# Distributing memory, query and gate weight pieces differently over the attention units of a hybrid encoder block

### Which function is being tuned?

```python
h = rmsnorm(x, g_mix_pre[l])
z = h @ w_in[l]
(fq, fk, fv, flog, sq, sk, sv, mq, glog) = jnp.split(z, split_idx, axis=-1)
y_fox = fox_attention(fq, fk, fv, logf) @ w_o_fox[l]      # 8 heads x 64, forget bias, causal
y_swa = swa_sink_attention(q_s, k_s, v_s, sinks[l]) @ w_o_swa[l]   # 8 query heads, 2 kv heads
mem_n = rmsnorm(mem, g_mem[l])
y_mem = memory_cross_attention(mq, mem_n, w_mem_kv[l]) @ w_o_mem[l]  # 4 heads x 128, 256 tokens
gates = jax.nn.sigmoid(glog + b_branch[l]).reshape(b, s, N_BRANCH, D_MODEL)
merged = gates[:, :, 0] * y_fox + gates[:, :, 1] * y_swa + gates[:, :, 2] * y_mem
x = x + rmsnorm(merged @ w_out[l], g_mix_post[l])
h = rmsnorm(x, g_ffn_pre[l])
a, c = jnp.split(h @ w_ffn_in[l], 2, axis=-1)
x = x + rmsnorm((jax.nn.silu(a) * c) @ w_ffn_out[l], g_ffn_post[l])
```

### What does the change do?

The table below shows which pieces each unit gets; the numbers are pieces.

| | unit 0 | 1 | 2 | 3 | 4 | 5 | 6 | 7 | 8 | 9 | 10 | behind |
|---|---|---|---|---|---|---|---|---|---|---|---|---|
| before | sq 4 | memk 1 | memk 1 | memk 1 | memk 1 | memv 2 | memv 1 | memv 1 | mq 4 | gate 0 | gate 1 | gates 2 to 5 |
| after | sq 4 | memk 2 | memk 2 | memv 2 | memv 2 | mq 4 | gate 0 | gate 1 | gate 2 | gate 3 | gate 4 | gate 5 |

A gate has four pieces. The order of the pieces in memory is the same. The projection of the first branch (`wo(0, 0)`) now stands ahead of the outputs of unit 10, and the sigmoids run in the order 0, 2, 4, 1, 3, 5. The transposes of the memory queries stand ahead of the pieces of unit 9.

```diff
-KEYS_FROM = (25, 26, 29, 30, 33, 34, 38, 39)
-HEADS_FROM = (61, 62, 63, 64, 65, 66)
-TAIL_FROM = (47, 48)
+KEYS_FROM = (24, 28, 31, 34, 37, 40, 45, 50)
+HEADS_FROM = (72, 73, 74, 75, 76, 77)
+TAIL_FROM = (58, 59)
...
+GATED = (0, 2, 4, 1, 3, 5)
...
-        for u, pieces in enumerate([sq, *memk, memv[0] + memv[1], memv[2], memv[3], mq, gates[0]]):
-            if u == 8:
+        for u, pieces in enumerate([sq, memk[0] + memk[1], memk[2] + memk[3], memv[0] + memv[1], memv[2] + memv[3],
+                                    mq, *gates[:5]]):
+            if u == 5:
                 self.add("gate_room")
             self.slot(u, pieces)
-        self.slot(10, gates[1])
         self.add("sigmoid", 0)
-        self.put_all(gates[2][:2])
-        self.add("sigmoid", 1)
+        self.put_all(gates[5][:2])
         self.outputs(9)
         self.unit_turns(10)
-        self.put_all(gates[2][2:] + gates[3][:1])
+        self.add("sigmoid", 2)
+        self.put_all(gates[5][2:])
         self.add("out_split", 1)
-        self.put(gates[3][1])
-        self.add("sigmoid", 2)
-        self.put_all(gates[3][2:])
+        wo = lambda b, h: self.pieces_of("wo", ("wo", b, h), 2, lambda g, w: [("merge", b, h, g, w)])
+        self.put_all(wo(0, 0))
         self.outputs(10)
         self.add("attention_read")
-        self.put_all(gates[4][:2])
-        self.add("sigmoid", 3)
-        self.put_all(gates[4][2:] + gates[5][:1])
         self.add("sigmoid", 4)
-        self.put_all(gates[5][1:])
-        self.add("sigmoid", 5)
-        wo = lambda b, h: self.pieces_of("wo", ("wo", b, h), 2, lambda g, w: [("merge", b, h, g, w)])
-        self.put_all(wo(0, 0) + wo(1, 0))
+        self.put_all(wo(1, 0))
+        for n in (1, 3, 5):
+            self.add("sigmoid", n)
         self.put_all(wo(2, 0))
...
         if u == 9:
             self.add("fox_read")
+            self.turn("mq")
...
-            if (u, n) == (9, 1):
-                self.turn("mq")
...
-                dve.wait_ge(gated, 2 * b + h + 1)
+                dve.wait_ge(gated, GATED.index(2 * b + h) + 1)
```

### Where does the old version spend its time?

The page is one execution under the profiler, slowest core; times in us unless marked ns, Lnnn a source line. Parts: engine busy times, 40 slices in busy tenths (PEclk is TensorE's granted clock), DMA queues, the critical chain, the costliest instruction groups (busy, mean ns, idle before and its releaser), DMA issues.

```text
span 389.6 us, 4847 instructions; the slowest of 8 cores (387.8 to 389.6 us)
## 1 busy us (share of the span) xinstructions
PE 363.7 (93%) x1734; PEld 292.9 (75%) x1734; DVE 301.3 (77%) x357; ACT 257.4 (66%) x364; POOL 54.9 (14%) x57
## 2 busy tenths in 40 slices
PE   6899999999998889999989999988779999999993
PEld 6688778888888679988867788766658888888872
DVE  3667524756777877877799999799869998899892
ACT  2587424746545767768866998576668767777771
POOL 2489200000050440000223000000210000000001
PEclk9899999999999989999999999999989999999998
DMA  8999510930341785356459999999999999999921
GB/s 229 334 322 334 181 56 0 294 85 0 108 163 54 216 274 186 136 177 223 140 144 336 176 270 294 290 338 341 331 309 323 339 332 336 299 337 342 324 100 54
DMA packets 25544, 88.91 MB, mean 228 GB/s; under 512 B 2984, under 2 KB 3240, under 8 KB 25512
## 3 DMA queue, kind: packets, MB, share of 16 engines
q1 hardware_dynamic: 23616, 84.42, 67.6%
q10 hardware_dynamic: 1904, 4.18, 4.1%
HBM read 88.06 MB, written 0.52 MB: 227 GB/s over the span
## 4 chain that ended last, share of the span: by engine, by line
PE 43%; DVE 29%; DMA 12%; ACT 8%; issue 6%; ACTq 0%; SPq 0%; DVEq 0%; POOLq 0%; POOL 0%
DVE w_lo L973 12%; DMA raw<-in_weights 8%; DMA raw_keys<-in_weights 5%; PE acc L1426 5%; PE acc L1432 5%; PE acc L387 5%; PE acc L389 5%; PE acc L388 5%; PE acc L1429 5%; PE turn_ps L1498 2%; DVE fk L1049 2%; ACT fk L829 2%; ACT w_hi L744 2%; PE wide L1408 2%; PE wide L1414 2%
## 5 line engine op out<-in xcount | busy, mean ns | idle before, releaser
L973 DVE TENSOR_TENSOR w_lo<-raw,w_hi 128x1024 fp32r<-128x1024 f32 x54 | 67.3, 1263 | 13.8 <-ACT w_hi L744 13.4
L973 DVE TENSOR_TENSOR w_lo<-raw_keys,w_hi 128x1024 fp32r<-128x1024 f32 x49 | 60.3, 1251 | 4.2 <-ACT w_hi L744 3.5
L744 ACT ACTIVATE w_hi<-raw 128x1024 fp32r<-128x1024 f32 x56 | 57.6, 1055 | 5.7 <-DMA raw<-in_weights 5.3
L744 ACT ACTIVATE w_hi<-raw_keys 128x1024 fp32r<-128x1024 f32 x50 | 51.6, 1055 | 3.0 <-DMA raw_keys<-in_weights 2.4
L387 PE MATMUL acc<-w_hi,xg 128*128 128x512 f32 (+1 forms) x80 | 30.8, 385 | 4.2 <-DVE w_lo L973 4.2
L389 PE MATMUL acc<-w_hi,xg 128*128 128x512 f32 (+1 forms) x80 | 30.5, 381 | 0.0
L388 PE MATMUL acc<-w_lo,xg 128*128 128x512 f32 (+1 forms) x80 | 30.4, 380 | 0.0
L973 DVE TENSOR_TENSOR w_lo<-raw_heads,w_hi 128x1024 fp32r<-128x1024 f32 x24 | 28.2, 1219 | 1.6 <-ACT w_hi L744 1.1
L1426 PE MATMUL acc<-w_hi,hT_hi 128*128 128x512 f32 x88 | 29.2, 413 | 0.0
L1432 PE MATMUL acc<-w_lo,hT_hi 128*128 128x512 f32 x88 | 28.1, 401 | 0.0
L1254 POOL TENSOR_SCALAR stat<-stat 128x1 f32<-128x1 f32 x3 | 2.9, 979 | 168.3 <-ACT merged L967 90.1
(11 more groups left out here) (229 smaller groups left out, 851.0 us busy)
## 6 DMA issues: line engine op xcount, KB each, us to landing
raw<-in_weights SPq DMA_DIRECT2D x56, 512.0 KB, 7.1
raw_keys<-in_weights SPq DMA_DIRECT2D x50, 512.0 KB, 18.6
raw_heads<-in_weights SPq DMA_DIRECT2D x24, 512.0 KB, 19.2
raw_tail<-in_weights SPq DMA_DIRECT2D x10, 512.0 KB, 19.1
raw<-in_x_rows SPq DMA_DIRECT2D x8, 512.0 KB, 12.9
x_in<-in_x_blocks SPq DMA_DIRECT2D x6, 512.0 KB, 12.4
gate_bias<-in_b_branch ACTq DMA_DIRECT2D x6, 256.0 KB, 11.1
x_in<-in_x_blocks SPq DMA_DIRECT2D x4, 256.0 KB, 9.0
```

The source lines that it names most:

```text
L744: act.activation(out, in_, ACT.Copy).then_inc(signal, 1)
L973: dve.tensor_tensor(out, whole, f32(high), ALU.subtract).then_inc(signal, 1)
```

### What were the times without the change?

| what | value |
|---|---|
| device time, median of 3 | 394.19 us (390.65 to 395.44) |
| profiled execution: its own time, its span | 391.46 us, 389.6 us |
| TensorE, VectorE, ScalarE busy in the span | 93%, 77%, 66% |
| DMA, mean rate over the span | 228 GB/s |
| low part of a piece, VectorE, mean | 1,263 ns |
| high part of a piece, ScalarE, mean | 1,055 ns |
| forty slices of the span, DMA share in tenths | 8999510930341785356459999999999999999921 |

### What did the forecast say?

The prediction took TensorE to pace units 1 to 7 and the feed-forward part, VectorE the later units. Terms +18, -17 and -1.5 us gave about zero to one microsecond saved: 393 us, range 388 to 398.

### Faster or slower?

The edit cost 1.3% of the run time.

The kernel after takes 398.6 us (median of four runs, 397.7 to 399.6) against 394.25 us before (median of four), a ratio of 1.0131 with a 95% interval of 1.0087 to 1.0176: about 5 us slower. The times are medians of all runs of a kernel, but in some runs the cores of one die or of both show a lower clock and take longer, so the ratios, and for one kernel the readings of the trace, leave those out.

What follows compares the result with a forecast made beforehand.

Steps and rivals of the forecast that it cites:

- no change: Whole kernel: time within 2% of before, chance 0.80; faster by over 2% had 0.12, slower by over 2% 0.08.
- The sum of moved work: Units 1 to 7 go from 46 to 64 us, 18 more; the VectorE-bound stretch behind the scores loses 17 us.
- TensorE's price of a unit: Interleaved units: 3.45 us without pieces, about 2.75 per memory piece, 1.4 per query or gate piece; about 9.0 when full.
- the three late units stay as they are: The three late attention units, paced by VectorE at about 11 us each, were taken as unchanged, adding nothing to the sum.
- The wait that the chain shows as a transfer should ease: A 21.86 us weight transfer in the chain: weights consumed earlier should ease it, counted as 1.5 us saved.
- The other side: Three four-piece forgetting-branch units run at 11 us as queues of nearly full engines wait, adding 5 us: 399 us.

### Why the prediction missed

I forecast 393 us, 388 to 398, no change; the kernel took 398.6 us, 1.31% more than before (0.87% to 1.76%) and just above the range.

**The main cause.** The change is slower because it makes TensorE wait for a VectorE that is behind. In the kernel after, transposes wait 5.2 us in unit 9 for VectorE's low part of the memory queries, with 1.9 us more at the lower clock behind it, and 3.3 us in unit 2 for the low part of the window keys. Moving twelve pieces into earlier units is by itself worth nothing that can be measured. With the query transposes put back, the memory pieces dealt one, two, two and three, the 2 MB of rows and gains loaded later and GpSimd's three pieces moved along, the gate pieces are where the change put them, and the kernel takes 0.9989 of the time before (0.9926 to 1.0051). Taking back the last of these edits, GpSimd's pieces left where their numbers fell, gave 1.0031 (0.9983 to 1.0080). From there, the query transposes ahead again gave 1.0083, two memory pieces in unit 1 again gave 1.0066, the early loads again gave 1.0128. These intervals overlap from one step to the next. What separates the first three steps is the start of the feed-forward part, read core by core; for the loads it is VectorE's wait for a gate bias, up to 5.3 us with the early loads and none with the late ones. The kernel before was not tried with the late loads, so it may hold a little that they would have freed there too: VectorE waits up to 1.5 us for a gate bias on five of its cores.

**The sum of moved work was nearly right, as a difference.** I had said that units 1 to 7 go from 46 to 64 us, 18 more, and that the part behind the last scores takes 17 us less. Counted from score to score, units 1 to 7 took 49.8 us before and 68.6 after, 18.8 more; with the memory pieces dealt one, two, two and three they took 66.7 to 67.2 us, so 1.4 to 1.9 of this come with the wait in unit 2. Both sums were low by some 4 us and the error dropped out. The part from unit 10's scores to the feed-forward part fell from 75.1 to 56.5 us, 18.6 less; with the waits eased by the four edits it was 58.3 us, 16.8 less.

**TensorE's price of a unit was right.** I had said 9.0 us for two memory pieces or four others, and about 9.3 for the gate units of the forgetting branch, where VectorE is nearly as full. Units 3 to 7 took 8.9, 9.0, 9.3, 9.0 and 9.0 us. Unit 2 took 15.0, of which 2.3 us were there before as well: I priced the memory pieces by TensorE's time and did not ask what VectorE has to do behind each one ahead of the window keys' low part.

**The step that failed: "the three late units stay as they are".** Unit 9 went from 12.8 to 18.1 us, 5.3 more, out of the 6.0 us by which the feed-forward part starts later (units 1 to 7 add 18.8, unit 8 adds 0.5, unit 9 adds 5.3, the part behind takes off 18.6). Its four pieces and its scores are the same, but the query transposes moved ahead by two pieces, which makes three groups of transposes in a row where the kernel has two banks for them, so that the third waits until VectorE has taken the low part of the first. I read the diff's line and gave it no price. Made alone in the kernel before, it costs 4.2 us in unit 9 and 1.7 us in the kernel (1.0043, 1.0003 to 1.0083). The rest is a lag of VectorE: the transposes wait 3.9 us there and 5.2 us after the change, 1.3 us more, about one low part of 1.2 us. Where the query transposes stand behind the second piece of unit 9, they wait 1.1 us in the kernel before, 2.4 us with the moved pieces, and 1.4 us once GpSimd's pieces are back in the late units. So the constant that the diff leaves alone accounts for 1.0 of the 1.3 us; that the last 0.3 us has the same source was not shown.

**"The wait that the chain shows as a transfer should ease", counted at 1.5 us.** This term was too large. The transfer of 21.86 us was long, but VectorE hardly stood still for it: on the slowest core of the kernel before it waited 1.0 us in all for high parts from 225 to 290 us. The transfer is gone from the slowest core's chain after the change (transfers have 7% of the span there, a gate bias alone 3%; before they had 12%), and in the kernel with the four edits the part behind the last scores is shorter by the moved work alone, 16.8 us, with nothing on top. Instead another transfer came to the fore once both TensorE waits were shortened, the gate bias: it was issued behind 1.5 to 2 MB of rows and gains on the same queue, took up to 19.4 us to land and left VectorE idle for up to 5.3 us. With the 2 MB loaded later the ratio was 1.0031 instead of 1.0128, and no core waited for the bias. In the kernel after itself this wait is 0.7 us at most; that TensorE's waits gave the transfers time there is the likely reason. The Trainium skill, in "DMA: Bandwidth & Descriptors", section "Queues, rings and completion order", says that on each DMA engine the descriptors are consumed in ring order; the trace agrees in so far as the same bias lands within 8.0 us once the 2 MB are not ahead of it, though loading them later also takes them out of the traffic of that time, and no run tells the two apart. The late loads alone, in the kernel after, were not tried.

**The other side.** I had named 399 us as the strongest way to a slower kernel, by three full units of the forgetting branch that run at 11 us each. The time was near by luck and the mechanism was wrong: those units ran at 9.0 to 9.3 us.

### What carries over to other kernels?

When work is dealt anew over pipelined units, price the lag of the engine that frees the buffers, not its load alone: a wait is decided by what stands ahead in that engine's queue at that moment. Look in the diff for any operation that now comes third where there are two buffers, and for constants that name pieces by number, since they move without being edited. When removing one wait changes nothing, look for the wait that it had hidden before calling it harmless: here the transposes put back alone gave 1.0167 against 1.0131 of the whole change, and the same edit was worth 0.5% once the loads were out of the way and the memory pieces dealt anew.

### What did the runs show of the hardware?

In the kernel after, TensorE's wait of 3.3 us in unit 2 was followed by the lower clock on most cores: from 150 to 160 us the mean granted clock was 0.67 to 0.86 on six of eight cores and 1.00 on two. In the kernel before, without this wait, it was 1.00 on all eight in these 10 us, though four of them have 0.83 in the 10 us ahead, where TensorE's longest wait was 1.8 us. The same program thus differs by core: the time from unit 1's scores to the feed-forward part ranged over 4.1 us (152.6 to 156.7), with waits of transposes that were the same to 0.1 us, and the two cores that kept the full clock are the two shortest. A gate bias of 256 KB took between 3.0 us (with the loads late) and 19.4 us (with the loads early, the transposes put back and the memory pieces dealt anew) to land; the slowest were issued behind 1.5 to 2 MB on the same queue.
